# Memory keys and values moved to the start, k/v copies moved to VectorE, last-stage norms shifted, scratch stores issued at first use

**Profile.** The page is one execution under the profiler, slowest core; times in us unless marked ns, Lnnn a source line. Parts: engine busy times, 40 slices in busy tenths (PEclk is TensorE's granted clock), DMA queues, the critical chain, the costliest instruction groups (busy, mean ns, idle before and its releaser), DMA issues.

```text
span 2916.4 us, 45183 instructions; the slowest of 8 cores (2883.6 to 2916.4 us)
## 1 busy us (share of the span) xinstructions
PE 2387.8 (82%) x13976; PEld 1186.1 (41%) x13976; DVE 1192.2 (41%) x2394; ACT 890.9 (31%) x2186; POOL 389.3 (13%) x806
## 2 busy tenths in 40 slices
PE   4779996989989998888899564768786987897996
PEld 1335442444444444444454232323343443444453
DVE  2314342454454544543543135342434444444442
ACT  1112221452443433533443252221312131224210
POOL 1000012111111101133442111010001001000100
PEclk9979998999999999999999776668898999999998
DMA  7993577446545445266686824454674426153432
GB/s 165 221 225 117 166 210 175 164 122 199 165 137 186 137 131 165 100 153 172 141 175 165 191 79 106 118 165 132 181 168 163 161 88 224 55 184 102 162 136 87
DMA packets 102994, 444.12 MB, mean 152 GB/s; under 512 B 20624, under 2 KB 33552, under 8 KB 67696
## 3 DMA queue, kind: packets, MB, share of 16 engines
q1 hardware_dynamic: 66896, 320.74, 32.5%
q0 software_dynamic: 35872, 120.51, 21.2%
HBM read 438.84 MB, written 94.97 MB: 183 GB/s over the span
## 4 chain that ended last, share of the span: by engine, by line
PE 61%; DMA 14%; DVE 7%; issue 7%; ACT 6%; POOL 2%; SPq 1%; DVEq 0%; ACTq 0%; POOLq 0%
PE ps L1212 23%; PE ps L1232 14%; PE ps L1248 3%; PE ps L2280 3%; PE ps L2326 3%; DVE arena L1554 2%; DMA wscr<-arena 2%; DMA arena<-w_gu 2%; DMA arena<-w_d 2%; DMA o_kv<-arena 2%; DMA arena<-wscr 2%; ACT arena L1510 2%; PE ps L1198 1%; PE ps L1347 1%; PE ps L1219 1%
## 5 line engine op out<-in xcount | busy, mean ns | idle before, releaser
L1212 PE MATMUL ps<-arena 128*128 128x512 bf16 x4224 | 990.5, 393 | 31.6 <-DMA arena<-w_gu 24.1
L1212 PEld LDWEIGHTS ps<-arena 128*128 128x128 bf16 x4224 | 418.2, 101 | 530.7 <-issue 106.0
L1232 PE MATMUL ps<-arena 128*128 128x512 bf16 x2200 | 498.2, 386 | 12.1 <-DMA arena<-w_d 11.8
L1568 DVE SCALAR_TENSOR_TENSOR arena<-arena,ps 128x512 f32<-128x512 f32 x264 | 181.3, 687 | 573.7 <-ACT arena L1424 573.7
L1232 PEld LDWEIGHTS ps<-arena 128*128 128x128 bf16 x2200 | 215.4, 99 | 270.8 <-issue 32.6
L1424 ACT ACTIVATE arena<-ps 128x512 f32<-128x512 f32 x264 | 158.2, 599 | 479.7 <-PE ps L1212 479.6
L1554 DVE SCALAR_TENSOR_TENSOR arena<-arena 128x1024 bf16<-128x1024 f32 (+1 forms) x136 | 174.0, 1280 | 215.0 <-POOL arena L1740 214.7
L1510 ACT ACTIVATE arena<-ps,arena 128x256 bf16<-128x256 f32 x384 | 176.8, 473 | 260.9 <-DVE arena L1659 260.7
L1411 ACT ACTIVATE arena<-arena 128x1024 bf16<-128x1024 f32 x136 | 143.4, 1056 | 228.3 <-DVE arena L2504 62.3
L1574 DVE TENSOR_TENSOR arena<-ps,arena 128x512 bf16<-128x512 f32 x264 | 182.2, 690 | 71.0 <-PE ps L1212 62.1
L1198 PE MATMUL ps<-arena 128*128 128x128 bf16 x952 | 82.7, 237 | 155.2 <-DVE arena L1554 155.0
(11 more groups left out here) (206 smaller groups left out, 2269.6 us busy)
## 6 DMA issues: line engine op xcount, KB each, us to landing
arena<-wscr SPq DMA_DIRECT2D x186, 1024.0 KB, 6.0
wscr<-arena SPq DMA_DIRECT2D x42, 1024.0 KB, 10.1
arena<-w_gu POOLq DMA_DIRECT2D x22, 1024.0 KB, 11.1
arena<-wscr SPq DMA_DIRECT2D x20, 768.0 KB, 4.5
arena<-xo SPq DMA_DIRECT2D x17, 512.0 KB, 10.6
hs<-arena POOLq DMA_DIRECT2D x17, 512.0 KB, 7.0
arena<-hs SPq DMA_DIRECT2D x17, 512.0 KB, 6.7
y<-arena POOLq DMA_DIRECT2D x17, 512.0 KB, 4.7
```

Of the source, the lines that this page charges most:

```text
L1212: ins = e.matmul(self.ps[f.i][:, 0:512], lhsT=wv[:, w, k, col], rhs=self.uT1[:, k, 0:512], start=(k == 0), stop=(k == 7))
L1232: ins = e.matmul(self.ps[f.i][:, :], lhsT=self.hT[:, s.f0 + k, x * 128:(x + 1) * 128], rhs=wv[:, k, :], start=(s.part == 0 and k == 0), st ...
L1568: e.scalar_tensor_tensor(out=t[:, 0:512], in0=t[:, 0:512], scalar=1.0, in1=self.ps[g.i][:, :], op0=ALU.add, op1=ALU.mult).then_inc(self.fr ...
```

**Timings so far.**

| what | value |
|---|---|
| median of 3 runs | 2929.8 us (2928.39 to 2933.04) |
| the profiled execution's own time, its span | 2917.95 us, 2916.4 us (core 1; cores 2883.6 to 2916.4) |
| TensorE, VectorE, ScalarE, GpSimd busy | 82%, 41%, 31%, 13% of the span |
| mean granted TensorE clock | 0.917 on core 1, 0.917 to 0.928 over the cores |
| TensorE clock in 1650 to 1950 us | 0.70, 0.69, 0.68, 0.64 in four stretches of 75 us |
| TensorE busy in 1650 to 1800 us | 37.46 and 34.16 us of 75 each |
| DMA share in 0 to 225 us | 0.76, 1.01, 0.87 |
| memory projection (L2351), 32 matmuls | 10.4 us |
| first-stage gate/up matmul (L1212), x4224 | 990.5 us, 234 ns of busy time each |
| copy of transposed probabilities, 128x1024 bf16 | 1032 ns on ScalarE (L1527), 681 ns on VectorE (L1676) |
| first weight load, store to scratch, reload, 1 MB | 11.1, 10.1, 6.0 us from issue to landing |

**Reference program.**

```python
# one layer; prompt (2 x 8192 tokens) and samples (128 x 8 tokens), d_model 1024, d_ff 2816
def memory_kv(mem, norm_g, w_k, w_v):              # mem: 256 rows of each prompt
    u = rmsnorm(mem, norm_g)
    return u @ w_k, u @ w_v                        # each 256 x 512, 4 heads of 128

def decoder_layer(x, ...):
    h = x + 0.5 * swiglu(rmsnorm(x), ffn1)
    q_a, k_a, v_a, q_b, k_b, v_b, g_a, g_b = split(rmsnorm(h) @ w_in)
    o_a = band_attn(rope(q_a), rope(k_a), v_a)     # window 128, with sinks
    o_b = mix over dilation 1, 4, 16 of band_attn(rope(q_b), rope(k_b), v_b)
    h = h + (sigmoid(g_a) * (o_a @ w_a) + sigmoid(g_b) * (o_b @ w_b)) @ w_out
    h = h + softmax(rmsnorm(h) @ w_q @ mem_k.T) @ mem_v @ w_o       # cross attention
    h = h + 0.5 * swiglu(rmsnorm(h), ffn2)
    return rmsnorm_final(h)
# k_a, v_a, k_b, v_b, mem_k and mem_v are outputs too
```

**Modification.** The memory tiles are loaded and normed after the norms of the first block, their projections run in block 1, and the results go to DRAM and come back ahead of the dilation-16 attention. The bf16 copy of k and v moves from GpSimd to VectorE. In the dilation-16 attention both the copy of the transposed probabilities and that of the result are VectorE's. In the last stage mixing, norms, gates, branches, output projection and queries stand one or two items later. Scratch stores of all weights but the first feed-forward's are issued at the job's first use, not two jobs ahead.

```diff
@@ plan_T
-        u.tev = "act" if u.n % 2 else "dve"
+        u.tev = "act" if u.n % 2 and u.kind != "16" else "dve"
@@ plan_memory (new, called in plan1 behind the first block's norms)
+    def plan_memory(self):
+        self.memn = []
+        for x in range(2):
+            ...
+            self.step("ld").t = t
+            n = self.new_norm(t, GMEMKV, self.MU, 128 * x, [(self.s_x[t.slot], 16 * t.nload)])
+            self.plan_na(n)
+            self.plan_nb(n)
+            ...
+        for n in self.memn:
+            self.plan_nc(n)
+        self.plan_gain(1, GMIX, [(self.s_u, self.memn[1].i + 1)])
@@ plan1
+            if i == 1:
+                for x in range(4):
+                    self.plan_mk("mk" if x < 2 else "mv", x % 2)
@@ chain_at
-            p = x - 1 if b.c == 3 else x
+            p = x if b.c == 3 else x + 1
...
-                if f == 3 + x // 2:
+                if f == 4 + x // 2:
                     self.plan_na(b.ng[x])
                     self.plan_nb(b.ng[x])
-                if f == 4 + x // 2:
+                if f == 6 + x // 2:
                     self.plan_nc(b.ng[x])
         for j in range(0, 8, 2):
-            if f == 7 + j // 2:
+            if f == 9 + j // 2:
                 self.plan_br(b, j)
                 self.plan_br(b, j + 1)
-            if f == 6 + j // 2 and not first:
+            if f == 8 + j // 2 and not first:
                 self.plan_ga(b, j)
                 self.plan_ga(b, j + 1)
-        if f == 11:
+        if f == 12:
...
-            for half in range(2):
-                self.plan_rows(b, half, "out", 8)
+            self.plan_rows(b, 0, "out", 8)
+        if f == 13:
+            self.plan_rows(b, 1, "out", 8)
...
-            if f == 12 + x // 2:
+            if f == 13 + x // 2:
                 self.plan_nq(b, x)
-            if f == 13 + x // 2:
+            if f == 14 + x // 2:
                 self.plan_nc(b.nq[x])
-        if f == 15:
+        if f == 16:
             for j in range(4):
                 self.plan_mq(b, j)
         for x in range(11 if b.c == 3 else 7):
-            if f == 16 + x // 2:
+            if f == min(21, 17 + x // 2):
                 self.plan_cross(b, x)
@@ plan3
-        (load, norm and transposes of the two memory tiles; plan_mk at k = 7, 9, 11, 13)
+        self.step("mkl")
@@ act_V, dve_V
-        if u.kind in ("1", "4", "16"):
+        if u.kind in ("1", "4"):
...
+        if u.kind == "16":
+            e.wait_ge(self.full[f.i], f.k)
+            e.tensor_copy(out=self.ost[u.os][:, :, 0:64], in_=self.ps[f.i][:, 0:256].rearrange("p (h d) -> p h d", h=4)).then_inc(self.free[f.i], 1)
@@ dve_qj, pool_qj
+        if s.j in (0, 1):
...
+            n, c = (512, 0) if s.j == 0 else (256, 512)
+            e.tensor_copy(out=t.kvt[:, c:c + n], in_=self.st[s.st % 2][:, 0:n]).then_inc(self.s_cast, 1)
...
-        e.tensor_copy(out=t.kvt[:, c:c + n], in_=st[:, 0:n]).then_inc(self.s_cast, 1)
         e.dma_start(out=self.o_kv[t.row:t.row + 128, c:c + n], in_=st[:, 0:n]).then_inc(self.s_kvo[s.st % 2], 16)
@@ sp, sp_ahead
                 self.sp_ahead(e, s.job)
+                self.sp_keep(e, s.job)
...
-                if j.store:
+                if j.store and j.name in ("gu1", "d1"):
...
+    def sp_keep(self, e, j):
+        if j.first and j.store and j.name not in ("gu1", "d1") and j.i not in self.kept:
+            self.kept.add(j.i)
+            e.wait_ge(self.s_w[j.slot], j.ready)
+            e.dma_start(out=self.wscr[j.i][:, :], in_=self.wslot[j.slot][:, 0:j.n]).then_inc(self.s_ws[j.slot], 16)
@@ sp_mkl (new)
+        self.filled(e, u.V)
+        e.wait_ge(self.s_mem, 32)
+        e.dma_start(out=self.MKT.rearrange("p h t -> p (h t)"), in_=self.mkt_d[:, :]).then_inc(self.s_mkl, 16)
+        e.dma_start(out=self.MV.rearrange("p x f -> p (x f)"), in_=self.mv_d[:, :]).then_inc(self.s_mkl, 16)
```

More of the change, by code:

```diff
@@ L138, in memory @@
         self.ob_d = dt("ob_d", [3, T_OWN, 264], F32, "Internal")
+        self.mkt_d = dt("mkt_d", [128, 1024], BF16, "Internal")
+        self.mv_d = dt("mv_d", [128, 1024], BF16, "Internal")
         self.cmkb = dt("cmkb", [16, 256, 512], BF16, "Internal")
@@ L267, in memory3 @@
         h = self.hT.rearrange("p f t -> p (f t)")
-        self.MU = h[:, 8192:10240].rearrange("p (k t) -> p k t", k=8)
+        self.at = self.o_Q
+        self.MU = c(4096).rearrange("p (k t) -> p k t", k=8)
+        self.mkb = [c(1024) for _ in range(2)]
+        self.MKT0 = c(2048).rearrange("p (h t) -> p h t", h=4)
+        self.MV0 = c(2048).rearrange("p (x f) -> p x f", x=2)
+        assert self.at <= self.o_Q + 16384
         self.at = self.o_oab
@@ L321, in semaphores @@
         self.s_mm = sem("branches_mixed")
+        self.s_mem = sem("memory_stored")
+        self.s_mkl = sem("memory_loaded")
         self.s_msk = sem("sample_masks")
@@ L361, in new_norm @@
         n.t, n.gain, n.uT, n.col, n.ready = t, gain, uT, col, ready
+        n.gs = self.gk[gain]
         n.tr = None
@@ L575, in plan @@
         self.blocks, self.own = [], {}
-        self.gk = {GFFN1: (0, 1), GMIX: (1, 1)}
+        self.gk = {GFFN1: (0, 1), GMEMKV: (1, 1)}
         self.blocks3, self.mls, self.mks, self.cks, self.xunits = [], [], [], [], []
@@ L621, in sample_slot @@
             self.slot_sample()
+    def plan_memory(self):
+        self.memn = []
+        for x in range(2):
+            t = Rec()
+            t.src, t.row = self.xm, 128 * x
+            t.slot, t.after = self.xfree.pop(0)
+            t.nload = self.pl.nth(("x", t.slot))
+            self.step("ld").t = t
+            n = self.new_norm(t, GMEMKV, self.MU, 128 * x, [(self.s_x[t.slot], 16 * t.nload)])
+            self.plan_na(n)
+            self.plan_nb(n)
+            self.xfree.append((t.slot, [(self.s_u, n.i + 1)]))
+            self.memn.append(n)
+        for n in self.memn:
+            self.plan_nc(n)
+        self.plan_gain(1, GMIX, [(self.s_u, self.memn[1].i + 1)])
     def plan1(self):
@@ L638, in plan1 @@
             self.plan_nc(n)
+        self.plan_memory()
         for i, b in enumerate(bl):
@@ L959, in plan_mk @@
         s.st = len(self.sts)
-        s.st_old = self.sts[s.st - 2]
+        s.st_old = self.sts[s.st - 2] if s.st >= 2 else None
         self.sts.append(s)
-        s.kvc, s.cast = self.pl.nth("kvc"), self.pl.count["cast"]
+        s.kvc, s.cast = self.pl.nth("kvc"), self.pl.count.get("cast", 0)
         s.kvo = self.pl.nth(("kvo", s.st % 2))
@@ L1080, in plan3 @@
         done = self.sbs[15].V
-        self.plan_gain(0, GMEMKV, [(self.s_u, self.blocks[-1].n1[-1].i + 1)])
         self.plan_gain(2, GMEMQ, [(self.full[done.i], done.k)])
@@ L1099, in plan3 @@
         self.plan_ga(c0, 4)
[L1100 to L1113, removed]
+        self.step("mkl")
         self.plan_ga(c0, 5)
-        for n in mem:
-            self.plan_nc(n)
-        self.plan_gain(0, GFFN2, [(self.s_u, mem[1].i + 1)])
+        self.plan_gain(0, GFFN2, [(self.s_u, self.blocks[-1].n1[-1].i + 1)])
         for r in range(16):
@@ L1127, in plan3 @@
                 self.plan_ga(c0, 5 + k // 2)
[L1128 to L1131, removed]
         self.last16 = len(self.seq) - 1
@@ L1315, in pe_S @@
                 self.read(e, q.last)
-            for q in self.mks:
-                self.read(e, q.tr or q.fill)
+            e.wait_ge(self.s_mkl, 32)
             for h in range(4):
@@ L1551, in dve_nb @@
         e.wait_ge(self.s_rstd, n.i + 1)
-        i, k = self.gk[n.gain]
+        i, k = n.gs
         e.wait_ge(self.s_gain[i], 16 * k)
@@ L1612, in dve_qj @@
         e.tensor_tensor(out=dst.rearrange("p (h d) -> p h d", h=n)[:, :, 0:16], in0=t1, in1=t2, op=ALU.add).then_inc(self.free[f.i], 1)
+        if s.j in (0, 1):
+            if s.j == 0:
+                if t.kvb_old:
+                    self.kvb_free(e, t)
+                self.read(e, f)
+            else:
+                e.wait_ge(self.s_kvc, s.kvc)
+            n, c = (512, 0) if s.j == 0 else (256, 512)
+            e.tensor_copy(out=t.kvt[:, c:c + n], in_=self.st[s.st % 2][:, 0:n]).then_inc(self.s_cast, 1)
     def dve_tq(self, e, s):
@@ L1752, in pool_qj @@
             return
-        if s.j == 0 and t.kvb_old:
-            self.kvb_free(e, t)
         st = self.st[s.st % 2]
@@ L1798, in sp @@
         do = {"const": self.sp_const, "ld": self.sp_ld, "v4": self.sp_v4, "v16": self.sp_v16, "gain": self.sp_gain, "ml": self.sp_ml, "sst": self.sp_sst,
-              "clk": self.sp_clk, "clv": self.sp_clv}
+              "clk": self.sp_clk, "mkl": self.sp_mkl, "clv": self.sp_clv}
         self.sp_at = 0
+        self.kept = set()
         for s in self.steps:
@@ L1814, in sp_const @@
         e.dma_start(out=self.sinkt, in_=self.sink_d[:, :]).then_inc(self.s_c[3], 16)
-        for i, g in enumerate((GFFN1, GMIX)):
+        for i, g in enumerate((GFFN1, GMEMKV)):
             e.dma_start(out=self.gain[i], in_=self.gains_d[g:g + 1, :].to_broadcast([128, D])).then_inc(self.s_gain[i], 16)
```

(24 more changed lines are left out.)

**Forecast.** TensorE, busy for 82% of the span, was taken to set the time, so the gain is the idle time ended less that opened. The terms summed to 93 us less; two thirds kept, 62 us, gave 2868 us, range 2832 to 2908.

**After the run.** The kernel now needs 0.6% less time.

The change made the kernel 0.6% faster: the median is 2916.2 us against 2929.8 us before, the ratio is 0.994 with a 95% interval of 0.9915 to 0.9965. The forecast was 2868 us.

The account below looks back on a forecast made before the run.

Parts of the forecast that it names:

- The last stage: Last stage: later items give norms of two tiles in four slack, 20 us off; mixing 12 off; reloads 10 off.
- The scratch stores: Last stage: reloads no longer queue behind stores that wait for a load to land; 10 of 27.4 us off.
- the rival: Last stage: late stores free slots about 10 us later, some ten first loads wait 8 us each; 2945 us; slower 0.05.
- The cast of k and v: k/v cast: TensorE waits 23.9 us for GpSimd's cast; on VectorE under 1 us each, 20 us off.
- The 16-step attention: 16-step attention: V waits 15.3 us for ScalarE's copies, 9.3 for VectorE's; all copies on VectorE take 20 us off.
- The memory rows: Start, block 1, 16-step attention: 20.5 us norm wait goes, projections 3 us less, about 6 and 6 against; net 11 less.
- Keeping two thirds of the sum: Whole kernel: removed waits uncover others and stores may hold slots longer, so 62 of 93 us are kept.

**Why the prediction was wrong.**

The main cause of the small gain is one placement in the last stage. The change splits the output projection over two items, the first half right behind the last branch matmuls and the second half one item on. With the first half moved beside the second, and all else as changed, the last stage takes 976.0 us instead of 1013.0, and the kernel takes 2865.5 and 2871.2 us, some 60 us less than before; as changed it takes 2916.2 us. The split costs 12.5 us in each of three blocks, on the mean of the cores: about 9 us of waits (at the place looked at, 3.0 for the branch sums and 6.5 for a reload whose slot is released only when the feed-forward matmuls just ahead of it end) and 3 us because the granted clock behind the waits is lower (0.81 and 0.73 there instead of 1.00). That the kernel without the split comes to the 2868 us of the forecast is in part luck: of the forecast's other terms two paid nothing and one paid more than it was given.

Point by point, with the forecast's terms:

- **The last stage, 42 us off (20 for norms, 12 for mixing, 10 for reloads): this is the step that failed.** It ended 9.1 us longer. With the items put back to their old places alone it is 20.6 us shorter, so the shift cost 20.6 us. The shift itself, without the split, pays 992.4 - 976.0 = 16.4 us, half of the 32 hoped for. On the mean of the cores the norm waits fell by 22.9 us (47.5 to 24.6), as forecast, and those for mixing by 3.9 us instead of 12; but the gate/up matmuls, which had waited 1.1 us for reloads, then waited 10.1. I read the shift as slack for norms and counted only the waits that it takes away; I did not lay the jobs of items 12 and 13 against the three weight slots, which would have shown a reload that starts only after the matmuls directly ahead of its user.
- **The scratch stores, 10 us off because reloads no longer queue behind them, and as the rival a way to 2945 us because a late store holds its slot.** With the stores put back to two jobs ahead the span is 17.3 us longer, 12.4 of it in the last stage. The sign was right, but by another way than forecast: the waits of gates and branches for reloads, from which the 10 us were to come, are 26.2 us with the stores ahead and 27.7 us with the late ones. It is the waits for norms and mixing that fell, by 11.1 and 5.3 us; why is open. The rival's time did not come; of its mechanism there is at most a trace, as the gate/up matmuls wait 7.1 us more for reloads.
- **The cast of k and v, 20 us off: wrong.** In block 2 the projections took 70.7 us before and 70.0 us with the cast on VectorE and the stores as before. The wait followed the cast to its new engine (17.1 us before, 15.4 us after). What it waits for is the store of k and v out of two staging buffers, which lands 17.4 us after its issue. With only an eighth of the rows stored it lands after 17.7 us, so its size does not set the time. In the trace the store's first packet starts 14.5 us after its issue, just as the last packets of a 1 MB load go out that was issued 5 us ahead of it on the same GpSimd queue; it is so on all eight cores. The Trainium skill, in "DMA: Bandwidth & Descriptors" under Two DMAs through the same engine are not ordered, says that within one queue of one DMA engine descriptors start in order. The trace agrees. No run here took the load away, so what the store would take without it is not measured.
- **The 16-step attention, 20 us off: nearly right.** With the copies back on ScalarE alone this stretch is 15.3 us longer, and V (the product of probabilities and values) waits 35.0 us instead of 20.2.
- **The memory rows, 11 us off: they paid nothing.** The 16-step stretch is 27.2 us shorter for the move. But norming them first delays the first gate/up matmul by 10.4 us (forecast 6), and their projections cost 16.8 us in block 1, where the forecast had 7.5 us of matmuls and 6 us of waits for weights. The start is delayed by way of GpSimd: the first weight loads stand behind the memory norms in its order and are issued at 40.26 instead of 30.93 us. In block 1 the 32 projection matmuls took 10.2 us, as long as in their old place (10.4), because they stand between waits (2.6 us for their weights, 3.9 us for the copy of a result) and the last 16 of them took 6.5 us at a granted clock of 0.55. With the memory rows put back alone the span is 7.3 us shorter, which is no more than the stretches that the move does not touch can make.
- **Keeping two thirds of the sum** was a guess at how much uncovered waits give back. It could not stand for terms that paid nothing, nor for one that cost 20.6 us.

The measured terms close only roughly. By the stretch that each touches, memory 0, copies -15.3, cast -0.7, shift +20.6 and, by the whole span, stores -17.3 give 13 us less; the mean span of the cores fell by 4.4 us (2899.8 to 2895.4). Taken by whole spans alone, memory +7.3, copies -8.9, stores -17.3 and shift +28.1 would even give 9 us more. Each figure is from one profiled execution, in which untouched stretches move by some microseconds, and the parts of the change need not add. The shift's 20.6 us and the split's 37.0 us are well beyond that. The median time fell by 13.6 us; the spread between executions of one kernel is of that order (2924 to 2937 us for the kernel before in the last comparison), so the two are not at odds.

**What to carry to other kernels.**

Before moving a step that brings its own weights, write down which earlier job holds its slot and when that one ends: a reload is covered only by work between the slot's release and the need. Here that decided 37 us, more than the 26 us of norm waits that fell away in the stage (51.3 to 25.3 on the mean of the cores). When a wait names an engine, follow the chain one step further before moving the work to another engine, since a wait behind a staging buffer moves along: here it led to a store queued behind a weight load. And work moved to the start of a kernel has to be priced by everything that stands behind it in each engine's order, the first weight loads above all: here the move saved 27.2 us in one place and cost 27.2 us in two others.

**What the runs showed of the hardware.**

- A store of 32 KB landed 17.7 us after its issue where one of 256 KB in its place took 17.4 us; the medians over the kernel are 2.4 and 3.8 us. None of its packets started in the first 14.5 us (the 256 KB one), until the packets of a 1 MB load issued before it on GpSimd's queue had gone out; after that both stores were through in 3.6 us.
- After idle times of 3.0 and 6.5 us the next 32 matmuls ran at a granted clock of 0.81 and 0.73 on average, that is partly at 1.2 GHz; single matmuls took up to 631 ns instead of 379. Waits of 9.5 us so cost 14.1 us at this place. Not every wait of that length was followed by a lower clock: a wait of 3.33 us for weights that ended at 2272.0 us, in the same kernel, left the mean at 1.00 in 2266 to 2281 us. The Trainium skill, in "TensorE: Matmul & The Clock Gate" under Part 1, says that the clock depends on how busy TensorE has been recently. The trace agrees, with 1.00 in the same place when the waits are gone.
